# A decoder trunk: layer norm scale moved to VectorE, row products and constant matmuls on TensorE, last down projections by column halves

## The diff under test

Gains are loaded as 32 rows and transposed on TensorE instead of element by element. The second halves of all four first blocks are row products. ScalarE writes the first norm's values. The layer norm's subtract, scale and shift are two passes on VectorE instead of one there and two on GpSimd. Constant matmuls (`stay_busy`, whose results nobody reads) stand in TensorE's waits. The last down unit of each dense sub-layer, and of the last expert, goes by column halves, each of which releases its own part of the output. In the output product of the gating unit the conditioning units stand at other places in the stream.

```diff
     for j in range(8):
         split(1)
-        ada(int(j % 2 == 0))
+        ada(int(j in OUT_ADA))
...
-ROW_BLOCKS = (0, 2)
+ROW_BANKS = (0, 1, 2, 0)
...
-                if DENSE_RING <= n < DENSE_RING + 8:
-                    sp.wait_ge(acc_summed, (n - DENSE_RING) // 2 + 1)
-                elif n >= DENSE_RING:
+                if n >= DENSE_RING:
                     sp.wait_ge(units_dve, n - DENSE_RING + 1)
...
-                if n == 1:
+                if n == 3:
                     sp.dma_start(x_sb[:], t["x"].rearrange("a (c p) n -> p (a c) n", p=P)).then_inc(s_x, 16)
                 if n == 3:
                     for k in range(4):
                         g = t[("mix_norm_g", "ffn_norm_g")[k % 2]][k // 2]
-                        sp.dma_start(vecs[:, 8 * k:8 * k + 8], g.rearrange("(k p) -> p k", p=P),
-                                     allow_slow_non_contiguous=True).then_inc(s_vec, 16)
+                        sp.dma_start(vec_rows[8 * k:8 * k + 8, :], g.rearrange("(k p) -> k p", p=P)).then_inc(s_vec, 16)
...
             split(W_SGU_IN)
-            norm_hi(0, 0)
             split(W_SGU_IN + 1)
-            norm_hi(0, 1)
+            act.wait_ge(mod_ready, 4)
+            act.wait_ge(mulv_ready, 1)
+            for c in range(NCH):
+                for half in range(2):
+                    norm_half(0, c, half)
...
-            for j in range(4):
-                pool.wait_ge(v_norm, 2)
-                pool.wait_ge(ln_full[j % 2], 32 * (j // 2 + 1))
-                for c in range(NCH):
-                    v = v_sb[:, c, 512 * j:512 * j + 512]
-                    nc.gpsimd.tensor_tensor(v, v, ln_rows[:, j % 2, 0, :], ALU.mult).then_inc(v_scaled, 1)
-                    pool.wait_ge(v_scaled, 2 * j + c + 1)
-                    last = nc.gpsimd.tensor_tensor(v, v, ln_rows[:, j % 2, 1, :], ALU.add)
-                last.then_inc(v_ready, 1)
...
             def add_row(k):
 
-                dve.wait_ge(row_summed, k // 2 + 1)
+                dve.wait_ge(row_summed, k + 1)
...
-            def add_output(gate, c):
+            def add_output(k, gate, c, units):
 
                 for half in range(2):
+                    if c and half:
+                        dve.wait_ge(units_pe, units)
+                    else:
+                        dve.wait_ge(half_down, 3 * (k - 1) + 2 * c + half + 1)
...
             ada(0)
-            normalize(0, 0)
             ada(2)
             add_row(0)
-            ada(3)
+            normalize(0, 0)
+            normalize(0, 1)
             mod(0)
+            add_row(1)
             ada(4)
-            normalize(0, 1)
             mod(1)
             ada(6)
             add_row(2)
-            ada(7)
+            add_row(3)
             mod(2)
-            split(W_SGU_IN)
             mod(3)
             norm_scale(0)
...
+            def layer_norm(j):
+
+                dve.wait_ge(ln_full[j % 2], 32 * (j // 2 + 1))
+                for c in range(NCH):
+                    v = v_sb[:, c, 512 * j:512 * j + 512]
+                    V.scalar_tensor_tensor(out=v, in0=v, scalar=mv[:, c, 0:1], in1=ln_rows[:, j % 2, 0, :],
+                                           op0=ALU.subtract, op1=ALU.mult).then_inc(v_scaled, 1)
+                for c in range(NCH):
+                    v = v_sb[:, c, 512 * j:512 * j + 512]
+                    dve.wait_ge(v_scaled, 2 * j + c + 1)
+                    last = V.scalar_tensor_tensor(out=v, in0=v, scalar=rstd[:, c:c + 1], in1=ln_rows[:, j % 2, 1, :],
+                                                  op0=ALU.mult, op1=ALU.add)
+                last.then_inc(v_ready, 1)
...
-                    for c in range(NCH):
-                        V.tensor_scalar(v_sb[:, c, :], v_sb[:, c, :], mv[:, c, 0:1], rstd[:, c:c + 1],
-                                        ALU.subtract, ALU.mult).then_inc(v_norm, 1)
+                if b >= 4:
+                    layer_norm(b - 4)
             gating_out(0)
 
             split(W_SGU_OUT)
-            ada(16)
...
-            split(W_MOE + 1)
             dve.wait_ge(s_wr, 32)
             for c in range(NCH):
+                if c:
+                    split(W_MOE + 1)
                 dve.wait_ge(router_done, c + 1)
...
-                    dve.wait_ge(units_pe, W_MOE + NE * FU)
+                    if half:
+                        dve.wait_ge(units_pe, W_MOE + NE * FU)
+                    else:
+                        dve.wait_ge(y_side, 1)
                     V.tensor_tensor(y_sb[:, cols], bank[4 + half][:], gate2[:, cols], ALU.mult).then_inc(y_gated, 1)
...
+            def down_half(w, parity, c, half):
+
+                for kk in range(2):
+                    last = down_tile(w, parity, False, True, c, kk, half)
                 return last
...
                 pe.wait_ge(at_ready, i + 2)
-                down_part(w + 1, (i + 1) % 2, False, True, 0).then_inc(first_chunk, 1)
+                down_half(w + 1, (i + 1) % 2, 0, 0).then_inc(half_down, 1)
+                down_half(w + 1, (i + 1) % 2, 0, 1).then_inc(half_down, 1)
                 down_part(w, i % 2, False, False, 1).then_inc(units_pe, 1)
-                down_part(w + 1, (i + 1) % 2, False, True, 1).then_inc(units_pe, 1)
+                down_half(w + 1, (i + 1) % 2, 1, 0).then_inc(half_down, 1)
+                down_half(w + 1, (i + 1) % 2, 1, 1).then_inc(units_pe, 1)
...
                 if k:
                     norm_transposes(k, 0)
+                    stay_busy(3, 2)
...
+            def stay_busy(n, b):
+
+                for _ in range(n):
+                    mm(bank[b][:], ident, cst[:].rearrange("p k n -> p (k n)"), start=True, stop=True)
+
+            pe.wait_ge(s_cst, 16)
+            stay_busy(4, 7)
             pe.wait_ge(sc_ready, 1)
             row_sum(0)
-            pe.wait_ge(s_cst, 16)
+            stay_busy(1, 6)
+            row_sum(1)
             ada_sum(0)
+            pe.wait_ge(s_vec, 64)
+            tr(bank[2][:, 0:32], vec_rows[0:32, :], ident[0:32, 0:32]).then_inc(vec_tr, 1)
+            norm_transposes(0, 0)
+            norm_transposes(0, 1)
             ada_sum(1)
+            pe.wait_ge(vec_ready, 1)
             row_sum(2)
-            norm_transposes(0, 0)
+            row_sum(3)
             ada_sum(2)
-            norm_transposes(0, 1)
             ada_sum(3)
+            stay_busy(3, 1)
...
             for c in range(NCH):
                 norm_transposes(3, c)
+                stay_busy(3 if c == 0 else 2, 2)
                 pe.wait_ge(val_ready, 12 + 2 * c + 2)
...
             pe.wait_ge(mod_ready, 24)
+            stay_busy(2, 2)
             pe.wait_ge(sel_ready, 1)
...
+            def last_rows(w, parity, half):
+
+                for side in range(2):
+                    for kk in range(2):
+                        last = rows_tile(w, parity, half, False, True, kk, side)
+                    last.then_inc(units_pe if side else y_side, 1)
...
+            stay_busy(2, 2)
             gather()
```

More of the change, by code:

```diff
@@ L185, in trunk @@
         sc_t = at("sc_t", [384], f32, E0 + 14 * KB)
+        vec_rows = at("vec_rows", [P], f32, E0 + 14 * KB)
         rope_tmp = at("rope_tmp", [2, P], f32, E0 + 14 * KB)
@@ L278, in trunk @@
         raw_full = [sem(f"raw_full{i}") for i in range(MOE_RING)]
-        split_hi, units_dve, units_pe, first_chunk = (
-            sem(n) for n in ("split_hi", "units_dve", "units_pe", "first_chunk"))
+        split_hi, units_dve, units_pe, half_down = (
+            sem(n) for n in ("split_hi", "units_dve", "units_pe", "half_down"))
         acc0_full = [sem(f"acc0_full{i}") for i in range(2)]
@@ L285, in trunk @@
             sem(n) for n in ("s_cst", "s_x", "s_c", "s_vec", "s_ws", "s_pos", "s_invf", "s_decay", "s_wr", "s_fing", "s_out"))
+        mulv_ready = sem("mulv_ready")
+        vec_tr, vec_ready = sem("vec_tr"), sem("vec_ready")
         ln_full = [sem(f"ln_full{i}") for i in range(2)]
@@ L290, in trunk @@
             sem(n) for n in ("x_ready", "ss_ready", "xn_ready", "tr_ready", "val_ready", "h_hi_ready", "h_ready"))
-        gelu_done, v_norm, v_ready, fv_done, y_blk = (
-            sem(n) for n in ("gelu_done", "v_norm", "v_ready", "fv_done", "y_blk"))
+        gelu_done, v_ready, fv_done, y_blk = (
+            sem(n) for n in ("gelu_done", "v_ready", "fv_done", "y_blk"))
         t_done, at_hi, at_ready, silu_done, act_ready = (
@@ L308, in trunk @@
         back_full = [sem(f"back_full{i}") for i in range(NCH)]
-        most_done, y_gated, y_hi_ready, x_summed = (sem(n) for n in ("most_done", "y_gated", "y_hi_ready", "x_summed"))
+        most_done, y_side, y_gated, y_hi_ready, x_summed = (
+            sem(n) for n in ("most_done", "y_side", "y_gated", "y_hi_ready", "x_summed"))
         T_DENSE = 8 + STEPS + 8
@@ L498, in squares @@
                     .then_inc(ss_ready, 1)
[L500 to L504, removed]
             tables = [0]
@@ L561, in _ @@
                 take_root(c, c + 1)
+            act.wait_ge(vec_tr, 1)
```

(115 more changed lines are left out.)

## What the kernel has to compute

```python
sc = jax.nn.silu(c)
for i in range(2):
    mod = sc @ ada_w[i] + ada_b[i]                     # 1024 x 6144
    sh1, s1, g1, sh2, s2, g2 = split(mod, 6)
    h = rmsnorm(x, mix_norm_g[i]) * (1 + s1) + sh1
    y = chunked_sgu(h, ...) if i == 0 else retention(h, ...)
    x = x + g1 * y
    h = rmsnorm(x, ffn_norm_g[i]) * (1 + s2) + sh2
    y = swiglu(h, ...) if i == 0 else moe_swiglu(h, ...)   # top 2 of 8 experts
    x = x + g2 * y
return rmsnorm(x, final_norm_g)

def chunked_sgu(h, ...):
    u, v = split(gelu(h @ w_in), 2)                    # 1024 x 4096
    v = layernorm(v, ln_g, ln_b)                       # width 2048
    fv = einsum('gts,nsgd->ntgd', w_s * mask, v) + b_s
    return (u * fv) @ w_out
```

## Baseline

| | before |
|---|---|
| median of 3 runs | 1415.45 us (1413.89 to 1415.66) |
| profiled execution | 1416.47 us, span 1414.8 us |
| PE busy | 1340.9 us (95%) |
| DVE busy | 1189.1 us (84%) |
| ACT busy | 861.5 us (61%) |
| POOL busy | 70.5 us (5%) |
| DMA | 440.01 MB, mean 311 GB/s |

### Its profile

How to read it: one execution, slowest core, us unless ns; L and a number is a source line. 1 busy time by engine, 2 the same in 40 slices (tenths; PEclk the granted TensorE clock), 3 DMA queues, 4 the chain that set the end, 5 groups by cost and what they waited for, 6 DMA issues and landing times.

```text
span 1414.8 us, 17450 instructions
## 1 busy us (share of the span) xinstructions
PE 1340.9 (95%) x6015; PEld 1091.9 (77%) x6015; DVE 1189.1 (84%) x1231; ACT 861.5 (61%) x765; POOL 70.5 (5%) x62
## 2 busy tenths in 40 slices
PE   4799899999999999979999999999999999999994
PEld 0687778888878877768888888888888888888883
DVE  5999877888968866867898888888988898888887
ACT  1443345334363436446777877878778778787772
POOL 0008000000000000012000000000000000000000
PEclk8899999999999999979999999999999999999997
DMA  8997767999755854867999999999999999999960
GB/s 294 358 382 247 232 209 234 300 298 300 260 172 203 295 183 149 283 218 287 392 363 389 393 376 389 383 377 388 365 387 385 376 386 378 385 369 371 392 261 32
DMA packets 215685, 440.01 MB, mean 311 GB/s; under 512 B 14464, under 2 KB 54440, under 8 KB 215632
## 3 DMA queue, kind: packets, MB, share of 16 engines
q1 hardware_dynamic: 211248, 424.03, 83.9%
q0 software_dynamic: 4384, 15.31, 3.0%
HBM read 431.42 MB, written 7.88 MB: 311 GB/s over the span
## 4 chain that ended last, share of the span: by engine, by line
PE 86%; DVE 8%; ACT 2%; issue 2%; SPq 1%; DMA 0%; DVEq 0%; ACTq 0%
PE bank L1804 11%; PE bank L1806 11%; PE bank L1805 11%; PE bank L1503 7%; PE bank L1505 7%; PE bank L1504 7%; PE bank L1828 5%; PE bank L1826 5%; PE bank L1827 5%; PE bank L1521 3%; PE bank L1523 3%; PE bank L1522 3%; DVE acc L968 3%; DVE lo L945 2%; PE bank L1815 1%
## 5 line engine op out<-in xcount | busy, mean ns | idle before, releaser
L1357 DVE TENSOR_TENSOR lo<-raw,hi 128x2048 fp32r<-128x2048 f32 x261 | 597.0, 2290 | 90.3 <-ACT hi L488 88.6
L488 ACT ACTIVATE hi<-raw 128x2048 fp32r<-128x2048 f32 x261 | 500.0, 1919 | 123.9 <-PE bank L1806 74.3
L1804 PE MATMUL bank<-hi,g_hi 128*128 128x512 f32 x704 | 278.5, 396 | 0.9 <-DVE g_lo L1369 0.9
L1806 PE MATMUL bank<-hi,g_lo 128*128 128x512 f32 x704 | 274.9, 390 | 0.0
L1805 PE MATMUL bank<-lo,g_hi 128*128 128x512 f32 x704 | 274.4, 390 | 0.0
L482 ACT ACTIVATE hi<-raw 128x2048 fp32r<-128x2048 f32 x92 | 175.8, 1917 | 160.9 <-PE bank L1505 92.1
L945 DVE TENSOR_TENSOR lo<-raw,hi 128x2048 fp32r<-128x2048 f32 x92 | 213.9, 2332 | 43.0 <-ACT hi L482 42.8
L1503 PE MATMUL bank<-hi,h_hi 128*128 128x512 f32 x496 | 202.5, 408 | 15.5 <-DVE h_lo L1042 10.9
L1504 PE MATMUL bank<-lo,h_hi 128*128 128x512 f32 x496 | 196.5, 396 | 0.0
L1505 PE MATMUL bank<-hi,h_lo 128*128 128x512 f32 x496 | 196.2, 396 | 0.0
L968 DVE SCALAR_TENSOR_TENSOR acc<-raw,sc,acc 128x256 f32<-128x256 f32 x368 | 162.4, 514 | 10.7 <-DMA raw<-in_ada_w 10.7
(11 more groups left out here) (216 smaller groups left out, 1180.2 us busy)
## 6 DMA issues: line engine op xcount, KB each, us to landing
raw<-in_moe_w_gate_up SPq DMA_DIRECT2D x160, 1024.0 KB, 6.2
raw<-in_moe_w_down SPq DMA_DIRECT2D x88, 1024.0 KB, 6.1
raw<-in_ada_w SPq DMA_DIRECT2D x48, 1024.0 KB, 6.4
raw<-in_ret_w_in SPq DMA_DIRECT2D x24, 1024.0 KB, 6.3
raw<-in_ffn_w_gate_up SPq DMA_DIRECT2D x44, 512.0 KB, 4.8
raw<-in_sgu_w_in SPq DMA_DIRECT2D x16, 1024.0 KB, 14.5
raw<-in_moe_w_gate_up SPq DMA_DIRECT2D x32, 512.0 KB, 5.8
raw<-in_ffn_w_down SPq DMA_DIRECT2D x11, 1024.0 KB, 5.0
```

Source lines behind the costliest of these rows:

```text
L488: nc.scalar.activation(hi[w % SPLIT_RING][:], raw[k][:], copy).then_inc(split_hi, 1)
L1357: V.tensor_tensor(lo[w % SPLIT_RING][:], raw[k][:], hi[w % SPLIT_RING][:].bitcast(f32), ALU.subtract).then_inc(units_dve, 1)
L1804: mm(bank[b][:], gh, wh[:, cols], start=kt == 0, stop=False)
L1806: last = mm(bank[b][:], gl, wh[:, cols], start=False, stop=kt == KT - 1)
```

## Forecast, written ahead of the run

The prediction took TensorE to bound the dense stages before the experts wherever its operands come in time; 4.5 + 11 + 3.5 + 4 + 1 = 24 us saved gave 1391 us, 8 times in 10 between 1384 and 1399.

## Timing with the edit

New time over old: 0.985, so faster.

The changed kernel takes 1394.58 us (median of 4 runs, 1392.59 to 1394.98) against 1415.56 us (median of 4 runs) before: ratio 0.985, 95% interval 0.9833 to 0.9868, 21.0 us less.

| stretch | before, us | after, us | gained |
|---|---|---|---|
| start to first projection matmul | 46.7 | 40.3 | 6.4 |
| to the first transposes of the gating output product | 110.8 | 98.4 | 12.4 |
| to its last transposes | 39.0 | 38.6 | 0.4 |
| to the first transposes of the retention output product (two norm boundaries inside) | 370.7 | 371.2 | -0.5 |
| to its last transposes | 39.7 | 39.8 | -0.1 |

What follows compares the result with a forecast made beforehand.

Steps and rivals of the forecast that it cites:

- the start: Start to first projection matmul: row loads free SyncE's queue, first projection at 42 us instead of 46.67, 4.5 us gained.
- the gating unit: First projection to output product: layer norm scaling moved to VectorE keeps TensorE fed, about 102 us instead of 113, 11 gained.
- the norm boundaries: Two boundaries: first half of columns ready 1.4 us sooner, filled waits give back half-clock time, 3 to 4 us in all.
- the router stretch: Router, 20 us at a granted clock of 0.54: matmuls put into its waits gain 4 us.
- the last output: Last output of the kernel: 1 us gained.
- what is won ahead of the experts reaches the end: Expert stage: TensorE has hardly a wait there, so savings ahead of it should reach the end nearly whole.

## Afterwards

### Why the total was right, and which steps of it were not

The forecast was 1391 us from a sum of five savings, 24 us; measured were 1394.58 us and 21.0 us (21.6 us in the profiled spans). The sum came close in part because its errors offset each other: the start and the gating unit gave 3.3 us more than forecast, the norm boundaries, the router stretch and the last output 6.1 us less.

**The main cause was seen, and it is GpSimd.** The forecast said that GpSimd's scale and shift passes stretch VectorE's instructions in the gating unit, so that TensorE waits and loses clock. So it was in the kernel before: a conditioning half of 3.25 us took 9.98 us, splits came late, TensorE waited 3.1 us and then ran at half clock. With the passes put back on GpSimd alone the changed kernel took 1402.83 us instead of 1394.58 us, 8.3 of the 21.0 us gained and the largest single part. With the layer norm on VectorE and GpSimd multiplying constants into a tile that nobody reads it took 1405.2 us. With memsets in place of those products it took 1397.22 us, VectorE's instructions kept their length, and the gating stage took 98.4 us, as in the changed kernel. So what costs is not what GpSimd computes for the layer norm: it is products that read SBUF, the on-chip memory, beside VectorE, where memsets that only write it cost nothing. This is the contention that the Trainium skill describes in "SBUF — State Buffer", section "Who interferes with whom": a VectorE instruction with two SBUF inputs contends with a GpSimd instruction that reads SBUF, not with one that only writes it. The three runs agree, and a GpSimd product of 5.47 us beside two undisturbed splits shows that it holds in both directions.

**The size of that stage came from more than GpSimd.** The forecast took 11 us for it, with its start at full clock; the stretch from the first projection matmul to the output product became 12.4 us shorter (110.8 to 98.4 us). In the profiles 4.9 us of this returned with GpSimd's passes, and 2.1 us returned in the kernel without constant matmuls, whose first projection matmuls ran at half clock. Some 4 us lie between the first spatial matmul and the output product (22.6 us before, 18.6 after, and still 18.6 with GpSimd's passes put back). Before, TensorE waited 2.78 us there for VectorE, which had a split, the conditioning half of unit 16 and another split ahead of what was waited for. So I put these 4 us to the move of that unit, which was not run alone. The last 1.4 us are clock: behind the same wait of 3.13 us 13 matmuls followed at half clock in the kernel before, and 6 in the one with GpSimd's passes put back.

**The start was undersized: 4.5 us forecast, 6.4 us measured.** The first projection came at 40.25 us, not at 42. The forecast had the last conditioning load at 32 us and 10 us of work behind it; in the trace the row product on this load starts at 29.9 us and 10.3 us follow, so it is the load's time that was off. With the gains loaded element by element again it came at 43.3 us (kernel 1397.81 us), so the queue is worth 3.0 us; without any constants it came at 42.1 us, so the constants, and with them TensorE's clock during the row products, are worth 1.9 us; the other 1.5 us I put to the order of work and the row products, which were not run alone.

**The step that failed: the norm boundaries, 3 to 4 us at two places.** They gave -0.5 us. The forecast had two assumptions here, and both were wrong. The first was that an output half released 1.4 us sooner starts the chain 1.4 us sooner. In the kernel before VectorE had waited only 0.54 us for that half (0.55 us at the second boundary); until then it was at the split and at the norm's scale. So 0.5 us at each boundary is all there was. The second was that a filled wait gives back half-clock time. At full clock the first norm half ended 1.5 us sooner, in front of a split that was not sooner, so TensorE waited 1.93 us for it instead of 0.39, and nothing was won. At the first boundary eight matmuls at half clock followed behind that wait, some 1.6 us lost on top; at the second the wait was 1.92 us and the clock stayed full. Without the constants at these two places and ahead of the gather the kernel took 1393.55 us, and the stretch with the two boundaries was 1.5 us shorter. The Trainium skill says in "TensorE: Matmul & The Clock Gate", section "What's actually happening", that half rate is the default and activity releases it; the trace of the first boundary agrees (matmul spacing 0.43 us behind the wait, 0.23 us later). What counts is which wait comes last, and that one wasn't filled.

**The router stretch was right only in sum of gain and loss.** The forecast put matmuls into the router's waits and took 4 us for it; 2.8 us came of it. Last norm and router gave 4.6 us, since their matmuls ran at full clock (16 of them 1.95 us instead of 3.59). Selection and gather then took 13.4 us instead of 11.6: on VectorE the second chunk's logits waited 1.8 us behind a split that was done before them in the kernel before, and the two constants ahead of the gather kept TensorE 2.65 us after its operand was there. Without constants anywhere the router part was 3.6 us longer and the gather part 2.2 us shorter (kernel 1396.68 us); without the two at the gather and those at the dense boundaries it was 1.0 us shorter.

**The last output, 1 us forecast, gave 0.1 us.** The first half of columns is released sooner, but VectorE first reads it at 1378.4 us, after other work and 2.55 us with nothing to wait for in the profile, and TensorE's last matmul for either half ended before 1371 us.

That what is won ahead of the experts reaches the end was right: from their first matmul to the scatter 757.8 us before and 757.7 us after.

### What to carry to other kernels

When VectorE has two-input work on SBUF and sets the pace, passes on GpSimd that read SBUF are no free help: here 16 of them made VectorE's other instructions some 16 us longer, and taking them over cost it about 8.6 us (four blocks at 2.8 us, less a pass of 2.6 us). Before filling a wait with idle matmuls, find the next thing that TensorE will wait for: if that does not move, the time comes back as a wait there. Constants in front of an operand that is nearly ready are pure delay. Before splitting an output to release half of it sooner, look at whether the reader is free at that moment.

### What was not expected of the hardware

- GpSimd memsets (about 1.0 us each, 128x1024) beside VectorE's two-input instructions cost VectorE nothing; GpSimd products of two SBUF inputs (about 1.5 us each) doubled a conditioning half (3.25 to 6.38 us), and the layer norm's own passes took it to 9.99 us.
- Behind a wait of 1.93 us at one norm boundary TensorE ran eight matmuls at half clock, and behind one of 1.92 us at the next boundary of the same run none. Two waits of 1.2 and 1.1 us at the same place of the program went with a granted clock of 0.84 over 11 us in four of the eight profiled kernels and of 1.00 in the other four. A short wait had no fixed price in clock here.
- Row-wise loads of the four gain vectors hold SyncE's queue 1.8 us, element-wise ones 14.2 us in the kernel before and 11.9 us in the changed one, in which no weight load is issued.
